# Expert rows gathered in quarter rows and turned by VectorE; expert results added in HBM

## The chip, the cores and the metric

The kernel runs on one core of one Trainium2 chip. The metric is the device time of one execution in microseconds (us); the profile's span runs from the first to the last instruction of one profiled execution. Engines: PE is TensorE (PEld its weight loads), DVE is VectorE, ACT is ScalarE, POOL is GpSimd, SP is the sync engine, which here issues most DMAs (SPq). All data is fp32.

## The reference, cut to what matters

One layer of a hybrid decoder runs over 576 tokens (512 of a prompt, 64 of samples). The change lies in its last part, the mixture of experts, and what follows:

```python
h = RMSNorm(x) * (1 + scale_f) + shift_f
scores = sigmoid(h @ w_router)                      # 64 experts
top_idx = top_k(scores + router_bias, 8)            # 8 experts a token
top_w = scores[top_idx] / sum * 2.5
# rows sorted by expert, each expert padded to blocks of 128 rows
def one_block(args):
    xb, e = args                                    # xb: (128, 1024)
    return swiglu(xb, we_gate[e], we_up[e], we_down[e])   # width 256
y = segment_sum(y_rows * row_w, row_tok) + swiglu(h, ws_gate, ws_up, ws_down)
x = x + gate_f * RMSNorm(y)
```

A token has 8 expert rows, in blocks of 8 different experts. `swiglu(x, wg, wu, wd)` is `(silu(x @ wg) * (x @ wu)) @ wd`. An expert's three matrices are 3 MB.

## The kernel before, in words

Each engine has its own instruction stream, and semaphores order them by hand. After attention, the output projection and the router, each block's table column says for its 128 rows which token it takes (`rowtok`), which of the 4608 token-expert rows it writes (`addrow`) and with which weight (`wtab`). A row that stands for padding has an index out of range, and the DMA skips it. `NBLK` is an upper bound; the data gives 70 blocks here, of 64 experts.

The expert loop handles two blocks in one turn (`Fori(0, rounds)`, 34 turns, with two blocks more behind it). Block b has the buffers j = b mod 2. For each block:

- POOL copies the column of row numbers (`icol`), gathers 128 rows of 4 KB from `h2rows` in HBM into `xg[:, j, :]` by one indirect DMA (L1124), two blocks or more ahead, and later writes the results `yb[:, j, :]` to `yrows` by one indirect DMA (`scatter`, L1148). At the start of each turn `columns(i)` copies the store's row numbers (`scol`, L1138) and weights (`wcol`, L1139) for both blocks.
- PE turns the gathered rows (`turn_rows`, 8 transposes of 128x128, L2563) into banks 0 and 1; ACT (L1435) and DVE (L1959) copy them to `xT`. Then come `gate_up` (8 matmuls of 512 columns), `turn` (2 transposes, L2580) and `down` (4 matmuls of 512 columns into banks 6 and 7).
- ACT and DVE do the SiLU and the product (L1440, L1963), and `result` (L1451, L1969), which scales banks 6 and 7 by `wcol` into `yb`. `down` of the next block waits until `result` has emptied the banks; `result` waits for `columns`.
- SP loads the 3 MB of the expert four ahead (L916, L918, L920) as soon as the last block of the expert in that slot is done (`d_done`).

PE's order in a turn is: `turn(0)`, `gate_up(1)`, `turn_rows(0)`, `down(0)`, `turn(1)`, `gate_up(0)`, `turn_rows(1)`, `down(1)`. A turn of POOL is: `columns`; then for j = 0, 1: gather, scatter; then a wait for both stores (`y_out`).

Behind the loop SP loads, for each of the 5 token tiles, the 8 rows of each token from `yrows` (18.9 MB in all, L969). DVE adds them to the shared expert's output (`summed`, L1991 to L1998), ACT squares and takes the root (L1479, L1484), DVE scales (L2015) and adds to `x1` (L2016), and SP stores (L975, L977).

Ahead of the loop, `block_rows` on PE sums one-hot products into `rowtok`'s bank, DVE makes the tables, and POOL issues the gathers of the first blocks.

Of the kernel before, what the change touches and what calls it, by code (L numbers as in the profile page):

```python
# [14 lines left out]
F32 = mybir.dt.float32  # L15
# [41 lines left out]
def plan():  # L57
# [95 lines left out]
    for key in routing_order():  # L153
# [6 lines left out]
        elif key[0] in ("pos", "cnt", "bexp"):  # L160
            fill(key, "D")
        elif key == ("rows", TILES - 1):
            fill(("rowtok",), "D", 7)
# [6 lines left out]
def routing_order():  # L170
# [17 lines left out]
    out += [("sgu", 4), ("rows", 0)] + down(3) + [("rows", 1), ("rows", 2)] + down(4)  # L188
    return out + [("rows", 3), ("rows", 4), ("bexp",)]
# [108 lines left out]
def consts():  # L298
# [38 lines left out]
    one[:, 3 * P + 45] = rows  # L337
    for g, w in enumerate(POOLW):
# [4 lines left out]
def build(nc, x_prompt, x_sample, cache_b1, cache_b2, cache_b3, cache_c, state_pool, c_prompt, c_sample,  # L343
# [14 lines left out]
    with ExitStack() as ctx:  # L358
# [32 lines left out]
        icol = sb("icol", [P, 2], U32)  # L391
# [8 lines left out]
        pid = misc[:, 45:46]  # L400

# [6 lines left out]
        yrows = nc.dram_tensor("yrows", [TOK * TOPK, D], F32, kind="Internal").ap()  # L408
# [58 lines left out]
        def qm_own(p, kind, b2, h=None):  # L467
# [68 lines left out]
        ytok = [at(n, TOPK * D) for n in (0, TOPK * D, 2 * TOPK * D, A_M, 0)]  # L536
# [40 lines left out]
        t_done, xt_act, xt_dve, gu_done, e_ready, a_ready, at_done, at_ready, d_done, y_act, y_dve = (  # L577
            sem(n) for n in ("t_done", "xt_act", "xt_dve", "gu_done", "e_ready", "a_ready", "at_done",
# [3 lines left out]
        dve_sum = sem("dve_sum")  # L582
        YPARTS = ((0, 4), (4, 6), (6, 8))
        f_in = [[sem(f"f_in{t}_{c}") for c in range(len(YPARTS))] for t in range(TILES)]
# [62 lines left out]
        ohs_used, rowtok_ready = sem("ohs_used"), sem("rowtok_ready")  # L647
        sact = at(A_R + 2760, 256)
# [6 lines left out]
        r0blk = starts[:, 3, :]  # L655

# [20 lines left out]
        def _(sp):  # L677
# [229 lines left out]
            for t in range(TILES):  # L907
                n = parts(t)
                sp.wait_ge(h_ready, TILES + t + 1)
                sp.dma_start(h2rows[toks(t), :], hbuf2[0:n, t % 2, :]).then_inc(h2_out, 16)  # L910
                if t + 1 < TILES:
                    sp.wait_ge(h2_out, 16 * (t + 1))
# [11 lines left out]
            for n in (0, 2, 1, 3):  # L924
                if n == 2:
                    sp.wait_ge(fills_done, INDEX[("sy", TILES - 1, 1)] + 1)
                    wait_emptied(sp, ("saT", TILES - 1))
                if n == 1:
                    sp.wait_ge(fills_done, INDEX[("rowtok",)] + 1)
                expert_weights(n, slice(n, n + 1))  # L930
            for n in range(3):
# [25 lines left out]
            for j in range(2):  # L957
                sp.wait_ge(xg_in[j], 16 * n_pairs + 16)
                sp.sem_inc(slot_freed, 1)
            sp.wait_ge(t_done, 2 * n_pairs)  # L960
# [4 lines left out]
            for t in range(TILES):  # L965
                if t == PT_:
# [1682 lines left out]
```

## Time and profile before

| what | value |
|---|---|
| median of 3 runs | 1850.89 us (1842.18 to 1851.36) |
| profiled execution, own time | 1849.39 us |
| its span | 1847.6 us |
| PE, DVE, ACT, POOL busy | 1665.6, 488.9, 340.4, 269.7 us |
| moved by DMA | 423.45 MB, mean 229 GB/s |
| granted TensorE clock, mean | 0.948 of 2.4 GHz |

A busy share is a mean over stages with different limits. Idle time of an engine that does not bound its stage costs nothing. For a DMA the profile gives the time from its start on the issuing engine to its landing.

### The profile page before, as it was taken

The numbers are of one execution on the slowest core, as the hardware profiler recorded it, in microseconds if no ns is written. First come the engines' busy times: TensorE is split into PE (matmuls) and PEld (weight loads), VectorE is DVE, ScalarE is ACT, GpSimd is POOL, SyncE is SP. The second block draws the span as 40 slices with busy tenths as digits, with TensorE's granted clock in tenths as the row PEclk, the third lists the DMA queues.
The fourth block names the chain that finished last, engine by engine and source line by source line (L and its number), as shares of the span: only waits on it lengthen the run. The fifth ranks groups of instructions, "written<-read, shape, count | busy, mean of one in ns | idle before, by whom it ended". The sixth has DMA issues, their size and how long they took to land.

```text
span 1847.6 us, 22748 instructions
## 1 busy us (share of the span) xinstructions
PE 1665.6 (90%) x7475; PEld 1038.8 (56%) x7476; DVE 488.9 (26%) x1001; ACT 340.4 (18%) x817; POOL 269.7 (15%) x511
## 2 busy tenths in 40 slices
PE   3599998998899899999979999999999999999920
PEld 2277886787677677745544444554444444444410
DVE  1330000257411111136841111111111111111149
ACT  2110000357330000014201111111111111111101
POOL 0120240032000000000011222222222222222200
PEclk7699999999899999999989999999999999999965
DMA  9972569432696952061155778876887788888466
GB/s 286 321 250 33 138 242 336 144 123 97 214 289 228 311 163 76 0 223 39 68 209 206 303 283 329 325 295 228 325 324 269 267 307 321 317 312 315 161 264 230
DMA packets 149263, 423.45 MB, mean 229 GB/s; under 512 B 20782, under 2 KB 86190, under 8 KB 121687
## 3 DMA queue, kind: packets, MB, share of 16 engines
q1 hardware_dynamic: 127091, 340.07, 51.9%
q0 software_dynamic: 22112, 82.54, 12.6%
q8 instruction: 42, 0.69, 0.2%
q14 instruction: 18, 0.15, 0.0%
HBM read 409.38 MB, written 94.60 MB: 273 GB/s over the span
## 4 chain that ended last, share of the span: by engine, by line
PE 81%; SPq 7%; DMA 5%; DVE 3%; issue 2%; POOL 1%; ACT 0%; POOLq 0%; DVEq 0%; ACTq 0%
PE bank L2025 74%; SPq L812 4%; PE bank L2563 3%; DMA arena<-yrows 1%; PE bank L2261 1%; DMA arena<-in_rel_bias 1%; PE bank L2580 1%; PE bank L2202 1%; DMA arena<-in_w_ada 1%; DMA arena<-in_cache_b 1%; SPq L718 1%; SPq L700 1%; SPq L727 1%; DMA arena<-in_w_in 0%; PE bank L2051 0%
## 5 line engine op out<-in xcount | busy, mean ns | idle before, releaser
L2025 PE MATMUL bank<-arena 128*128 (+11 forms) x6244 | 1543.6, 433 | 47.8 <-DMA arena<-in_w_ada 27.9
L2025 PEld LDWEIGHTS bank<-arena 128*128 128x128 f32 (+4 forms) x6244 | 890.0, 177 | 587.7 <-issue 451.7
L1963 DVE TENSOR_TENSOR arena<-bank,arena 128x256 f32<-128x256 f32 x70 | 29.7, 425 | 462.8 <-ACT arena L1440 462.8
L1180 ACT ACTIVATE arena<-bank 128x512 f32<-128x512 f32 (+6 forms) x147 | 72.5, 502 | 325.3 <-PE bank L2025 200.1
L1969 DVE TENSOR_SCALAR arena<-bank,wcol 128x512 f32<-128x512 f32 x70 | 52.5, 750 | 208.4 <-PE bank L2025 128.9
L1440 ACT ACTIVATE arena<-bank 128x256 f32<-128x256 f32 x70 | 26.9, 384 | 419.8 <-PE bank L2025 419.8
L2563 PEld LDWEIGHTS bank<-ident,arena 128*128 128x128 f32 x560 | 73.7, 191 | 44.0 <-issue 33.2
L1148 POOL DMA_INDIRECT yrows<-arena,scol x70 | 70.4, 1005 | 128.0 <-DVE arena L1969 81.9
L1451 ACT ACTIVATE arena<-bank,wcol 128x512 f32<-128x512 f32 x70 | 48.1, 687 | 214.3 <-PE bank L2025 132.6
L1500 DVE COPY arena<-bank 128x512 f32<-128x512 f32 (+6 forms) x59 | 34.6, 591 | 192.3 <-PE bank L2025 145.2
L2563 PE MATMUL bank<-ident,arena 128*128 128x128 f32 x560 | 74.6, 277 | 10.6 <-DMA arena<-h2rows,icol 10.6
L1124 POOL DMA_INDIRECT arena<-h2rows,icol x72 | 74.3, 1031 | 62.4 <-POOL icol L1121 60.5
L1065 POOL DMA_DIRECT2D out<-in_cache_b x24 | 12.1, 516 | 354.0 <-PE bank L2025 353.6
L1313 ACT ACTIVATE arena<-bank 128x288 f32<-128x288 f32 x48 | 19.7, 411 | 229.5 <-PE bank L2025 229.3
L1138 POOL COPY scol<-arena 128x1 uint32 x70 | 12.5, 179 | 274.4 <-DMA yrows<-arena,scol 274.4
L1959 DVE COPY arena<-bank 128x512 f32<-128x512 f32 x70 | 48.4, 692 | 14.2 <-PE bank L2563 10.8
L1435 ACT ACTIVATE arena<-bank 128x512 f32<-128x512 f32 x70 | 41.8, 597 | 53.1 <-PE bank L2563 53.1
L1780 DVE SCALAR_TENSOR_TENSOR arena<-bank,pscale,arena 128x288 f32<-128x288 f32 x16 | 8.3, 518 | 150.8 <-PE bank L2025 150.5
L2580 PEld LDWEIGHTS bank<-ident,arena 128*128 128x128 f32 x140 | 27.4, 196 | 32.7 <-issue 32.5
L1121 POOL COPY icol<-arena 128x1 uint32 (+1 forms) x72 | 13.2, 184 | 197.1 <-PE bank L2563 174.3
L1673 DVE SCALAR_TENSOR_TENSOR arena<-bank,arena 128x256 f32<-128x256 f32 (+1 forms) x40 | 21.7, 542 | 60.5 <-PE bank L2025 39.6
L1275 ACT ACTIVATE arena<-arena,nmx 128x128 f32<-128x128 f32 (+1 forms) x80 | 35.0, 439 | 4.8 <-DVE nmx L1677 3.6
(243 smaller groups left out, 703.2 us busy)
## 6 DMA issues: line engine op xcount, KB each, us to landing
arena<-in_we_gate SPq DMA_DIRECT2D x64, 1024.0 KB, 5.1
arena<-in_we_up SPq DMA_DIRECT2D x64, 1024.0 KB, 7.9
arena<-in_we_down SPq DMA_DIRECT2D x64, 1024.0 KB, 11.2
out<-in_cache_b POOLq DMA_DIRECT2D x8, 4080.0 KB, 16.7
arena<-in_w_ada SPq DMA_DIRECT2D x12, 2048.0 KB, 19.3
arena<-in_cache_b SPq DMA_DIRECT2D x96, 256.0 KB, 5.0
arena<-in_w_in SPq DMA_DIRECT2D x7, 2048.0 KB, 16.0
arena<-in_w_in SPq DMA_DIRECT2D x24, 512.0 KB, 7.1
```

What stands on the lines that cost most here:

```text
L812: sp.dma_start(biasP[:, n, pos:pos + w], bass.AP(tensor=toep.tensor, offset=h * P * GW + off, ap=[[GW - 1, P], [1, w]])).then_inc(biasp_in ...
L1124: pool.indirect_dma_start(xg[:, j, :], None, h2rows, bass.IndirectOffsetOnAxis(ap=icol[:, j:j + 1], axis=0), bounds_check=TOK - 1, oob_is_ ...
L1148: pool.indirect_dma_start(yrows, bass.IndirectOffsetOnAxis(ap=scol[:, j:j + 1], axis=0), yb[:, j, :], None, bounds_check=TOK * TOPK - 1, o ...
L1180: act.activation(out, pick(bank), ACT.Copy).then_inc(emptied["A"], 1)
L1275: ins = act.activation(v, v, ACT.Exp, bias=nmx[:, s % 4, h:h + 1], accum_out=den[:, s % 4, h:h + 1])
L1435: act.activation(xT[:, j, 0:512], psb[0][:, :], ACT.Copy).then_inc(xt_act, 1)
L1451: act.activation(yb[:, j, 0:512], psb[6][:, :], ACT.Copy, scale=wcol[:, j:j + 1]).then_inc(y_act, 1)
L1959: dve.tensor_copy(xT[:, j, 512:1024], psb[1][:, :]).then_inc(xt_dve, 1)
L1969: dve.tensor_scalar(yb[:, j, 512:1024], psb[7][:, :], wcol[:, j:j + 1], None, ALU.mult).then_inc(y_dve, 1)
L2025: return pe.matmul(out, lhsT, rhs, start=first, stop=last)
L2563: ins = pe.transpose(psb[k // 4][:, P * (k % 4):P * (k % 4 + 1)], xg[:, j, k:D:KD], ident[:, :])
L2580: ins = pe.transpose(psb[2 + j][:, k * P:(k + 1) * P], act3[:, 3 * j + 2, k:FF:2], ident[:, :])
```

## The change

Four things are changed together.

1. The gather of a block is four indirect DMAs. `h2rows` is seen as 2304 quarter rows of 1 KB; DMA g fetches for partition 32q + i the quarter q of the row that slot 32g + i of the block stands for. Its indices come from a new table `quads`, made by four small matmuls with 0/1 matrices (`pick`, a POOL copy of the identity's columns) and one DVE pass, in a new bank fill in PE's order.
2. DVE turns each block in one instruction, in squares of 32x32, from `xg` to `xT`. PE's 8 transposes a block and the two copies out of banks 0 and 1 are gone.
3. The stores of the expert results add into `yacc` (576 rows, in HBM), which starts with the shared expert's output. Since a token's rows stand in different blocks, a store waits for the landing of the store before it.
4. Behind the loop `yacc` is loaded (2.4 MB), normed and scaled; `x1`, stored to the outputs ahead of the loop, gets the result by five accumulating DMAs from POOL.

```diff
@@ sync @@
+                to = y_p[0, toks(t), :] if t < PT_ else y_s.rearrange("b t d -> (b t) d")
+                sp.dma_start(to, x1[0:n, t, :]).then_inc(x1_out, 16)
...
-            for n in (0, 2, 1, 3):
-                if n == 2:
-                    sp.wait_ge(fills_done, INDEX[("sy", TILES - 1, 1)] + 1)
-                    wait_emptied(sp, ("saT", TILES - 1))
-                if n == 1:
-                    sp.wait_ge(fills_done, INDEX[("rowtok",)] + 1)
-                expert_weights(n, slice(n, n + 1))
+            expert_weights(0, slice(0, 1))
+            sp.wait_ge(xg_in[0], 64)
+            sp.wait_ge(w_in_slot[0], 48)
+            sp.sem_inc(weights_in, 1)
+            expert_weights(1, slice(1, 2))
...
+            for t in range(TILES):
+                sp.dma_start(yacc[toks(t), :], ysh[0:parts(t), t, :]).then_inc(y_shared, 16)
+            expert_weights(2, slice(2, 3))
+            expert_weights(3, slice(3, 4))
...
             for t in range(TILES):
-                if t == PT_:
-                    sp.wait_ge(dve_sum, 1)
-                for c, (k0, k1) in enumerate(YPARTS):
-                    sp.dma_start(ytok[t][0:parts(t), k0 * D:k1 * D],
-                                 yrows.rearrange("(n k) d -> n (k d)", k=TOPK)[toks(t), k0 * D:k1 * D]
-                                 ).then_inc(f_in[t][c], 16)
+                sp.dma_start(ytok[t][0:parts(t), :], yacc[toks(t), :]).then_inc(f_in[t], 16)
@@ gpsimd @@
             def gather(j, col, ticks):
-                pool.tensor_copy(icol[:, j:j + 1], rowtok[:, col]).then_inc(icol_ready, 1)
+                pool.tensor_copy(icol[:, 4 * j:4 * j + 4].unsqueeze(1), quads[:, col, :]).then_inc(icol_ready, 1)
                 pool.wait_ge(icol_ready, ticks)
                 pool.sem_inc(gather_ticks, 1)
-                pool.indirect_dma_start(xg[:, j, :], None, h2rows,
-                                        bass.IndirectOffsetOnAxis(ap=icol[:, j:j + 1], axis=0),
-                                        bounds_check=TOK - 1, oob_is_err=False).then_inc(xg_in[j], 16)
+                for g in range(4):
+                    pool.indirect_dma_start(xg[:, j, 256 * g:256 * g + 256], None, quarters,
+                                            bass.IndirectOffsetOnAxis(ap=icol[:, 4 * j + g:4 * j + g + 1], axis=0),
+                                            bounds_check=4 * TOK - 1, oob_is_err=False).then_inc(xg_in[j], 16)
             def scatter(i, j):
                 pool.wait_ge(cols_ready, 4 * i + 2 * j + 2)
+                if j:
+                    pool.wait_ge(y_out[0], 16 * i + 16)
                 pool.wait_ge(y_act, 2 * i + j + 2)
                 pool.wait_ge(y_dve, 2 * i + j + 2)
-                pool.indirect_dma_start(yrows, bass.IndirectOffsetOnAxis(ap=scol[:, j:j + 1], axis=0),
-                                        yb[:, j, :], None, bounds_check=TOK * TOPK - 1, oob_is_err=False
-                                        ).then_inc(y_out[j], 16)
+                pool.indirect_dma_start(yacc, bass.IndirectOffsetOnAxis(ap=scol[:, j:j + 1], axis=0),
+                                        yb[:, j, :], None, bounds_check=TOK - 1, oob_is_err=False,
+                                        compute_op=ALU.add).then_inc(y_out[j], 16)
...
             with pool.Fori(0, rounds) as i:
                 columns(i)
                 for j in range(2):
-                    pool.wait_ge(t_done, 2 * i + j + 3)
+                    pool.wait_ge(xt_dve, 2 * i + j + 3)
                     gather(j, bass.ds(2 * i + j + 4, 1), 2 * i + j + 5)
                     scatter(i, j)
-                for j in range(2):
-                    pool.wait_ge(y_out[j], 16 * i + 16)
+                pool.wait_ge(y_out[1], 16 * i + 16)
...
+            for t in range(TILES):
+                pool.wait_ge(f_out, t + 1)
+                pool.dma_start(to, ytok[t][0:parts(t), :], accum_op=ALU.add).then_inc(y_fin, 16)
@@ vector @@
+            def rows_turned(j, count, landed, free):
+                dve.wait_ge(xg_in[j], landed)
+                if free is not None:
+                    dve.wait_ge(gu_done, free)
+                dve.transpose(xT[:, j, :].rearrange("p (c g i) -> p c g i", c=KD, g=4),
+                              xg[:, j, :].rearrange("p (g i c) -> p c g i", g=4, c=KD)).then_inc(xt_dve, 1)
...
             with dve.Fori(0, rounds) as i:
+                rows_turned(0, 2 * i + 3, 64 * i + 128, 2 * i + 1)
                 gated(1, 2 * i + 2)
-                rows_turned(0, 2 * i + 3)
                 result(0, 2 * i + 1, 4 * i + 2)
+                rows_turned(1, 2 * i + 4, 64 * i + 128, 2 * i + 2)
                 gated(0, 2 * i + 3)
-                rows_turned(1, 2 * i + 4)
                 result(1, 2 * i + 2, 4 * i + 4)
...
-            def summed(t):
...
-                    dve.tensor_tensor(x1[0:r, u, :], x1[0:r, u, :], y, ALU.add).then_inc(f_out, 1)
+                    dve.scalar_tensor_tensor(y, y, st, g2mod[0:r, s, :], ALU.mult, ALU.mult).then_inc(f_out, 1)
@@ tensor @@
-                for k in range(KD):
-                    ins = pe.transpose(psb[k // 4][:, P * (k % 4):P * (k % 4 + 1)], xg[:, j, k:D:KD], ident[:, :])
-                ins.then_inc(t_done, 1)
...
+            for g in range(4):
+                ins = mm(bank[:, g * NBLK:(g + 1) * NBLK], pick[:, g, :], rowf, True, True)
+            close(ins)
```

## Rows read from the trace of the kernel before

**Rows 1.** The page's head and the chain that ended last, by engine.

```profile
span 1847.6 us, 22748 instructions
...
PE 81%; SPq 7%; DMA 5%; DVE 3%; issue 2%; POOL 1%; ACT 0%; POOLq 0%; DVEq 0%; ACTq 0%
```

**Rows 2.** Stretch: us, busy (x) of PE, PEld, DVE, ACT, POOL; PEclk, DMA share, GB/s.

```profile
977.80:1758.60 780.80, 780.80 (x2323) 388.54 (x2322) 126.93 (x204) 132.16 (x272) 169.32 (x340) 1.00 0.76 289
1768.70:1847.60 78.90, 0.00 (x0) 0.00 (x0) 61.03 (x51) 8.40 (x17) 0.97 (x1) 0.52 0.75 279
```

**Rows 3.** The chain that ended last, one block (start us, us, what).

```profile
1315.80 3.44 PE bank L2025 x8
1319.23 0.23 PE bank L2580 x2
1319.46 6.87 PE bank L2025 x16
1326.33 0.89 PE bank L2563 x8
```

**Rows 4.** Group by line in the loop: busy us, mean ns | idle before.

```profile
L1969 DVE TENSOR_SCALAR arena<-bank,wcol 128x512 f32<-128x512 f32 x68 | 51.0, 750 | 201.6 <-PE bank L2025 122.0 <-POOL wcol L1139 71.0 <-POOL scol L1138 8.5
```

**Rows 5.** Timeline of part of a turn: POOL, SP and DVE.

```profile
1319.48 0.34 SPq L916 DMA_DIRECT2D arena<-in_we_gate  x1
...
1320.99 1.00 POOL L1148 DMA_INDIRECT yrows<-arena,scol  x1 [2.87 <-DMA yrows<-arena,scol]
...
1330.20 0.18 POOL L1138 COPY scol<-arena 128x1 uint32 x1 [8.21 <-DMA yrows<-arena,scol]
...
1330.79 0.75 DVE L1969 TENSOR_SCALAR arena<-bank,wcol 128x512 f32<-128x512 f32 x1 [2.84 <-POOL wcol L1139]
1330.83 0.19 POOL L1121 COPY icol<-arena 128x1 uint32 x1
1330.90 0.34 SPq L916 DMA_DIRECT2D arena<-in_we_gate  x1
...
1331.87 1.03 POOL L1124 DMA_INDIRECT arena<-h2rows,icol  x1 [0.85 <-POOL icol L1121]
...
1333.20 1.01 POOL L1148 DMA_INDIRECT yrows<-arena,scol  x1 [0.31 <-issue]
```

**Rows 6.** Landings of L1148: all 70 stores; that of 1321.0; that of 1059.1.

```profile
DMA to landing us min/median/max: 3.2/9.1/11.0
...
DMA to landing us min/median/max: 8.7/8.7/8.7
...
DMA to landing us min/median/max: 4.2/4.2/4.2
```

**Rows 7.** The same columns as in Rows 2, while those two stores flew.

```profile
1059.10:1063.30 4.20, 4.20 (x11) 1.90 (x10) 0.00 (x0) 0.00 (x0) 1.02 (x1) 1.00 0.54 191
1321.00:1329.70 8.70, 8.70 (x28) 4.38 (x27) 1.12 (x2) 0.98 (x2) 0.99 (x1) 1.00 0.97 383
```

**Rows 8.** Line L1138 over the span (duration min/median/max, first and last start).

```profile
L1138 POOL COPY scol<-arena x70: 173/179/193, 977.8 to 1758.9; 128x1 uint32 x70
```

**Rows 9.** The chain that ended last, behind the loop.

```profile
1770.36 4.41 DMA yrows<-arena,scol
...
1778.19 26.07 DMA arena<-yrows
```

**Rows 10.** Groups by line behind the loop.

```profile
L2015 DVE SCALAR_TENSOR_TENSOR arena<-arena,stat 128x1024 f32<-128x1024 f32 (+1 forms) x5 | 6.4, 1283 | 0.2
...
L1479 ACT ACTIVATE arena<-arena 128x1024 f32<-128x1024 f32 (+1 forms) x5 | 5.3, 1057 | 60.5 <-DVE arena L1998 60.5
L1484 ACT ACT_TABLE_LOAD x1 | 1.3, 1283 | 0.0
```

**Rows 11.** Landings of DMAs that load `mods` rows, 256 to 512 KB each.

```profile
DMA to landing us min/median/max: 4.2/5.1/5.1
```

**Rows 12.** L1849, DVE reading with a stride: duration ns min/median/max.

```profile
L1849 DVE TENSOR_REDUCE arena<-arena x5: 1020/1029/1033, 844.8 to 896.9; 128x64 f32<-128x512 f32 x4, 64x64 f32<-64x512 f32 x1
```

## What was predicted before the change ran

> **What bounds the kernel now.** I read the chain by engine first: PE makes 81% of a span of 1847.6 us [rows 1]. The windows then split the span. In the 780.8 us of the expert loop PE is busy for all of it at a granted clock of 1.00, that is 2.4 GHz, while DVE, ACT and POOL are busy for 127, 132 and 169 us and the DMA engines for 0.76 of the time; in the last 78.9 us PE does nothing and DVE works for 61.0 [rows 2]. The chain inside one block has four pieces, 3.44 for `down`, 0.23 for `turn`, 6.87 for `gate_up` and 0.89 for the eight row transposes, 11.43 in all [rows 3]. A turn of two blocks takes (1758.9 - 977.8) / 34 = 22.97 us [rows 8], which is twice 11.43 plus a few tenths lost early. So PE bounds the loop and DVE with its loads bounds the tail.
>
> POOL is the engine to look at next. Its busy time is small, but its order is a loop of waits: in rows 5 it starts a store at 1320.99, and its next instruction, `columns` of the next turn, starts at 1330.20, after 8.21 us of waiting for that store. DVE's `result` starts at 1330.79, after `wcol`, and by the groups 71.0 us of the idle time before `result` already ends with `wcol` from POOL [rows 4]. That costs nothing yet, because `down` of the other block comes 6.87 us later.
>
> **What it removes.** Eight transposes a block leave PE, 0.89 us [rows 3]. PE alone would then need 2 x 10.54 = 21.08 us a turn. ACT and DVE lose a bank copy each.
>
> **What DVE gets.** One transpose of 128x1024 a block is not in the trace. A DVE pass of that size takes 1.28 us [rows 10]; one that reads 512 elements with a stride takes 1.03, so 2.06 for 1024 [rows 12]. I take 1.7. Either end lies in DVE's idle time (127 busy of 781 us, [rows 2]). `gated` and `result` are queued behind it on DVE, but its rows were gathered a turn earlier and `xT` is free about ten us before PE wants it. It costs 0; if its gather were late, `gated`, `turn` and PE would be late with it.
>
> **What POOL gets.** Let C be the start of `columns`. By rows 5 the copy of `icol` starts 0.63 later, the gather's DMA 1.67 later; it takes 1.03, and the next DMA follows 0.30 behind. Three more DMAs are 3 x 1.33 = 3.99, so store 0, queued behind them, starts at C + 1.67 + 1.03 + 0.30 + 3.99 = C + 6.99, where now it is C + 3.00. A quarter gather has as many indices as a whole one, so I take 1.03 for it; if the time went by bytes it would be 0.26, and C + 3.9. The gather for j = 1 (6 us) hides behind the flight of store 0.
>
> Store 1 now waits for store 0 to land. From a wait's end to the DMA's start is 0.85 (the gather after its copy, [rows 5]). When store 1 has landed the next turn starts: 1320.99 + 8.7 = 1329.69 against 1330.20, so 0.51 [rows 5, 6]. POOL's turn is one serial chain:
>
> P = 6.99 + 0.85 + 0.51 + L0 + L1 = 8.35 + L0 + L1.
>
> Who waits for it: `result(0)` waits for `columns`, `down(1)` waits for `result(0)`, and behind `down(1)` all of PE. `down(1)` can start at C + 1.4 at the earliest, so a P above 21.08 stops PE.
>
> **The flight of a store, L.** All 70 lie between 3.2 and 11.0 us, median 9.1 [rows 6]. The store at 1321.0 took 8.7 us with the DMA engines at 0.97 of their time and 383 GB/s; that at 1059.1 took 4.2 at 0.54 and 191 GB/s [rows 6, 7]. What differs is the 3 MB of an expert, which SP issues at 1319.48 and 1330.90, 1.5 and 2.3 us ahead of the stores at 1320.99 and 1333.20 [rows 5]. Is it so afterwards too? `down(1)` ends at C + 1.4 + 3.44 = C + 4.8, and its load starts near C + 5.1; `turn`, `gate_up` and `down(0)` put the second load near C + 15.7. Store 0 starts at C + 7.0, store 1 at C + 7.0 + 9.1 + 0.85 = C + 16.9. Both lie 1 to 2 us behind a load again, so I take 9.1 twice, and P = 26.55. Six of 70 blocks bring no load, since there are 64 experts; those stores take 4.2, which takes 0.4 off the mean.
>
> The adding in HBM is in no row. Below it is 0, and no reason makes an adding store cheaper than a plain one. Above, everything behind POOL's own 1.0 us doubles, 3.2 us for a store that flies alone [rows 5, 6]. I take 0.4, nearest to the plain store, which is the only store there is a row of; it cancels the six blocks.
>
> The Trainium skill, page Collectives: The Full Stack, section "Stop ④ — SDMA + CCE: where bytes move and the add happens", says that the unit that adds in the DMA engine makes it read, read, write "with the add free in between". Beside the rows this would be one more pass of 128 rows of 4 KB; at the 383 GB/s of rows 7 an estimate is 1.4 us a store, P = 29.3 and 2011 us. No run of before shows it.
>
> Loop: 34 x (26.55 - 22.97) = +121.7 us. PE's clock: it now waits some 5.5 us a turn. If the granted clock falls to 1.2 GHz then, `down` takes 3.44 longer, which is inside that wait, so 0.
>
> **The tail.** Before: last C to the end is 1847.6 - 1758.7 = 88.9 [rows 1, 8]. After: `result(0)` ends at C + 1.34, store 0 starts at 2.2 and lands with no load beside it in 3.2 [rows 6]; store 1 needs `down(1)` and `result(1)`, about C + 6.4, and lands in 4.4 like the last one now [rows 9], C + 10.8. A first tile of 512 KB is in 5.1 us later [rows 11] instead of the load of 18.9 MB that takes 26.07 of the chain [rows 9]. ACT squares five tiles at 1.06 with one table load of 1.28 [rows 10], some 8.6 with the small ones; DVE's last pass and reciprocal 1.6; POOL's wait 0.85; the last adding store 4.4. Sum 31.4, so -57.5. The adds of DVE, most of its 61.0 us, are gone; the store of `x1` moves ahead of the loop, onto SP's idle queue, at 0.
>
> **The front.** Four small matmuls and one DVE pass come between `rowtok` and the first gather, an estimate of 3 us, and three more DMAs, 4.0. Against them, SP now holds the second expert's load until the first gather has landed, which takes such a flight from about 9 to 4. I take +3, between -3 and +8.
>
> Sum: 1849.4 + 121.7 - 57.5 + 3 = 1916.6. The profiled execution's own time is 1.5 under the median of the runs, so 1918.
>
> **The rivals.**
> A (the forecast): POOL's chain bounds the loop, P from 24.85 to 29.2, 1860 to 2008 us. Chance 0.58.
> B: the stores fly free of the loads or the gathers issue by bytes, and the loop gets faster or nearly so. The phases above are mine, not the trace's. With one store free P = 8.35 + 9.1 + 4.2 = 21.65: 34 x -1.32 = -44.9, 1752 us. With both free PE bounds, P = 21.08, 1732 us. With gathers by bytes P is 23.5, 1814 us. It decides from L0 + L1 = 16.2 down: there P is 24.57, and 34 x 1.60 pays for the tail. For it speaks the 4.2 at 1059.1; against it the median of 9.1. Chance 0.27 that it is more than 0.5% faster. The Trainium skill, page DMA: Bandwidth & Descriptors, section "Anatomy of one DMA — SWDGE (gpsimd) path", gives about 2.0 us plus bytes at 436 GB/s, for 128 rows 3.2 us as an estimate, and would make it 1732; the trace agrees for stores that fly alone and not for the others.
> C: adding is dear. P above 29.2: with 1.6 us a store more, P = 29.75 and 2027 us; with the bound of 3.2, 32.95 and 2136. Chance 0.10.
> D: L0 + L1 within 0.27 us of 16.2, no change. Chance 0.05.
>
> 0.5% of the time, 9.3 us, is about what can be told from no change. Faster 0.27, same 0.05, slower 0.68 (A and C). The range for 8 in 10 runs from 1760, inside B with about 0.10 below it, to 2010, where C begins; A's own range is 1860 to 2008.
>
> **What would show it.** In the profile after: no matmuls of L2563; PE with idle time before `down`, released by DVE's `result`, and that by POOL's copies; `columns` every 26 to 27 us; store 1 starting 0.85 behind the landing of store 0; about 31 us from the last `columns` to the end. The forecast fails if stores land in less than 8.1 us on average, if a quarter gather issues in well under 1 us, or if adding costs more than 2 us.

## The result and the profile after

The changed kernel takes 1983.8 us (median of 4 runs, 1982.19 to 1988.96), the kernel before 1847.7 beside it: a ratio of 1.074, 95% interval 1.071 to 1.078. It is slower, as forecast, and by twice as much: 136 us instead of 67. The profiled execution took 1988.96 us by its own time, with a span of 1987.1. Times and ratios here are of a kernel's fast executions; only e1_plain_stores had slower ones, three of ten, which are left out.

The page of the changed kernel: engines, clock, the chain by engine and by line, and the groups.

```profile
span 1987.1 us, 21942 instructions
...
PE 1682.4 (85%) x6923; PEld 1002.4 (50%) x6924; DVE 522.4 (26%) x969; ACT 295.6 (15%) x747; POOL 536.1 (27%) x733
...
PEclk7699998998999999999899889898989989889896
...
DMA 38%; PE 35%; issue 9%; SPq 7%; POOL 6%; DVE 2%; POOLq 1%; ACT 0%; DVEq 0%; ACTq 0%
...
L2029 PE MATMUL bank<-arena 128*128 (+11 forms) x6252 | 1609.1, 446 | 222.3 <-ACT arena L1458 162.2
...
L1134 POOL DMA_INDIRECT arena<-h2rows,icol x288 | 293.2, 1018 | 128.1 <-issue 66.4
L1988 DVE TENSOR_SCALAR arena<-bank,wcol 128x512 f32<-128x512 f32 x70 | 52.5, 751 | 568.7 <-POOL wcol L1149 435.1
L1977 DVE STREAM_TRANSPOSE arena<-arena 128x1024 f32<-128x1024 f32 x70 | 141.7, 2024 | 60.0 <-DMA arena<-h2rows,icol 46.3
L1161 POOL DMA_INDIRECT yacc<-arena,scol x70 | 113.4, 1620 | 144.9 <-DMA yacc<-arena,scol 116.0
L1464 ACT ACTIVATE arena<-bank,wcol 128x512 f32<-128x512 f32 x70 | 48.1, 687 | 645.1 <-POOL wcol L1149 457.1
...
L1148 POOL COPY scol<-arena 128x1 uint32 x70 | 12.5, 178 | 279.2 <-DMA yacc<-arena,scol 279.1
```

PE had 81% of the chain before [rows 1]; now DMA leads with 38%, and by the page's chain by line 33% of the span is the stores into `yacc`. The last row says where POOL, which issues the stores, stood: 279 us, 8.2 a turn, waiting at the head of a turn for store 1. DVE's `result` waited 435 us for POOL's `wcol`, against 71.0 before [rows 4], and ACT's half of `result` (L1464) 457 us. PE in turn waited 162.2 us for ACT's copy of the turned block (L1458), which is queued on ACT behind that `result`: so POOL's late `columns` reach PE.

The stores' own line in the changed kernel, and the windows of its loop and of a like stretch in the kernel before. The columns are length, busy time and count of each engine, the granted clock, the share of the DMA engines and GB/s.

```profile
L1161 POOL DMA_INDIRECT yacc<-arena,scol x70: 1555/1622/1651, 992.0 to 1954.9; - x70
...
  DMA yacc<-arena,scol: 116.0, 30
...
  DVE arena L1988: 12.1, 2
...
DMA to landing us min/median/max: 3.7/10.5/11.4
```

```profile
1100.00:1700.00 600.00, 489.52 (x1098) 215.28 (x1097) 130.31 (x128) 54.63 (x126) 261.67 (x340) 0.91 0.69 241
```

```profile
1100.00:1700.00 600.00, 600.00 (x1785) 298.52 (x1784) 97.81 (x157) 102.02 (x210) 131.28 (x267) 1.00 0.79 302
```

PE is idle for 18% of the loop, and the DMA engines are less busy than before (0.69 against 0.79): neither is the bound by its rate. One turn of POOL in the timeline, from one `columns` to the next; C is the start of the first `scol` copy in it:

```profile
1409.89 0.18 POOL L1148 COPY scol<-arena 128x1 uint32 x1 [7.76 <-DMA yacc<-arena,scol]
1411.60 1.07 POOL L1134 DMA_INDIRECT arena<-h2rows,icol  x1 [0.86 <-POOL icol L1130]
1412.97 1.00 POOL L1134 DMA_INDIRECT arena<-h2rows,icol  x1 [0.31 <-issue]
...
1416.89 1.62 POOL L1161 DMA_INDIRECT yacc<-arena,scol  x1 [0.31 <-issue]
...
1429.24 1.62 POOL L1161 DMA_INDIRECT yacc<-arena,scol  x1 [4.70 <-DMA yacc<-arena,scol]
1440.45 0.18 POOL L1148 COPY scol<-arena 128x1 uint32 x1 [9.59 <-DMA yacc<-arena,scol]
```

Store 0 starts at C + 7.00, where the prediction had 6.99; store 1 starts when store 0 has landed, and the next turn when store 1 has. The difference of the spans closes. The loop, from first to last C, takes 960.8 us against 780.8, 28.26 a turn against 22.97: +179.9. From the last one to the end are 41.3 us against 88.9: -47.6. The first is at 985.0 against 977.8: +7.2. The sum is +139.5, which is 1987.1 - 1847.6.

### The profile page after: what moved, and what is told of

The parts are those of the page before. It is cut to its first block, busy times and chain, and to the rows that moved or that the text cites. A ratio compares the mean times of both kernels' runs of the same rounds, so it can differ in the third digit from the quotient of the medians.

```text
span 1987.1 us, 21942 instructions
## 1 busy us (share of the span) xinstructions
PE 1682.4 (85%) x6923; PEld 1002.4 (50%) x6924; DVE 522.4 (26%) x969; ACT 295.6 (15%) x747; POOL 536.1 (27%) x733
## 4 chain that ended last, share of the span: by engine, by line
DMA 38%; PE 35%; issue 9%; SPq 7%; POOL 6%; DVE 2%; POOLq 1%; ACT 0%; DVEq 0%; ACTq 0%
DMA yacc<-arena,scol 33%; PE bank L2029 33%; POOL arena L1134 4%; SPq L819 4%; DMA arena<-in_w_in 1%; DMA arena<-in_we_down 1%; PE bank L2265 1%; DMA pscale<-in_pool_scale 1%; PE bank L2206 1%; DMA arena<-in_w_ada 1%; DMA arena<-in_cache_b 1%; SPq L725 1%; SPq L707 0%; DMA mods<-arena 0%; SPq L734 0%
## 5 line engine op out<-in xcount | busy, mean ns | idle before, releaser
L2029 PE MATMUL bank<-arena 128*128 (+11 forms) x6252 | 1609.1, 446 | 222.3 <-ACT arena L1458 162.2
L2029 PEld LDWEIGHTS bank<-arena 128*128 128x128 f32 (+4 forms) x6252 | 920.3, 181 | 845.5 <-issue 707.6
L1134 POOL DMA_INDIRECT arena<-h2rows,icol x288 | 293.2, 1018 | 128.1 <-issue 66.4
L1977 DVE STREAM_TRANSPOSE arena<-arena 128x1024 f32<-128x1024 f32 x70 | 141.7, 2024 | 60.0 <-DMA arena<-h2rows,icol 46.3
L1161 POOL DMA_INDIRECT yacc<-arena,scol x70 | 113.4, 1620 | 144.9 <-DMA yacc<-arena,scol 116.0
L1464 ACT ACTIVATE arena<-bank,wcol 128x512 f32<-128x512 f32 x70 | 48.1, 687 | 645.1 <-POOL wcol L1149 457.1
L1068 POOL DMA_DIRECT2D out<-in_cache_b x24 | 12.1, 512 | 351.2 <-PE bank L2029 350.8
L1148 POOL COPY scol<-arena 128x1 uint32 x70 | 12.5, 178 | 279.2 <-DMA yacc<-arena,scol 279.1
L2586 PEld LDWEIGHTS bank<-ident,arena 128*128 128x128 f32 x140 | 27.0, 197 | 38.0 <-issue 36.3
L1130 POOL COPY icol<-arena 128x4 uint32 (+1 forms) x72 | 32.7, 454 | 30.0 <-DVE arena L1964 24.2
L1003 POOL TENSOR_TENSOR arena<-arena 128x1024 f32<-128x1024 f32 (+1 forms) x5 | 12.6, 2529 | 91.9 <-DVE arena L1561 91.9
L2265 PE MATMUL bank<-ident,arena 128*128 128x128 f32 x216 | 31.7, 295 | 4.1 <-issue 2.6
L1046 POOL MEMSET arena<- 128x3840 f32 (+1 forms) x2 | 6.2, 3086 | 105.2 <-PE bank L2029 105.2
```

Source lines behind the costliest of these rows:

```text
L1130: pool.tensor_copy(icol[:, 4 * j:4 * j + 4].unsqueeze(1), quads[:, col, :]).then_inc(icol_ready, 1)
L1134: pool.indirect_dma_start(xg[:, j, 256 * g:256 * g + 256], None, quarters, bass.IndirectOffsetOnAxis(ap=icol[:, 4 * j + g:4 * j + g + 1], ...
L1161: pool.indirect_dma_start(yacc, bass.IndirectOffsetOnAxis(ap=scol[:, j:j + 1], axis=0), yb[:, j, :], None, bounds_check=TOK - 1, oob_is_er ...
L1464: act.activation(yb[:, j, 0:512], psb[6][:, :], ACT.Copy, scale=wcol[:, j:j + 1]).then_inc(y_act, 1)
L1977: dve.transpose(xT[:, j, :].rearrange("p (c g i) -> p c g i", c=KD, g=4), xg[:, j, :].rearrange("p (g i c) -> p c g i", g=4, c=KD)).then_i ...
L2029: return pe.matmul(out, lhsT, rhs, start=first, stop=last)
```

## The experiments

For each run I read three distances in POOL's timeline, means over turns 3 to 32: from the first `scol` copy of a turn (C) to store 0, from it to store 1, from there to the next C. "Flight" is the trace's median time from the start of a store's DMA instruction to its landing. Times are medians. Each ratio, with its 95% interval, is to the kernel before as run beside that kernel (1847.7 to 1853.9 us). In the flights marked * the profile gives the landing of store 1 alone; the changed kernel's store 1 alone has 10.4, its store 0 10.7.

| run | C to store 0 | to store 1 | to next C | turn | flight | us | ratio |
|---|---|---|---|---|---|---|---|
| before | 3.24 | 10.23 | 9.37 | 22.85 | 9.1 | 1847.7 | 1 |
| changed kernel | 7.01 | 11.47 | 10.04 | 28.53 | 10.5 | 1983.8 | 1.074 [1.071, 1.078] |
| e1_plain_stores | 6.98 | 9.41 | 7.60 | 23.99 | 7.8* | 1832.9 | 0.990 [0.987, 0.993] |
| e2_store_first | 1.97 | 9.75 | 10.55 | 22.27 | 9.5 | 1789.8 | 0.970 [0.964, 0.975] |
| e3b_no_loads | 7.01 | 7.97 | 6.44 | 21.42 | 6.1* | 1783.4 | 0.965 [0.960, 0.969] |
| e4_one_gather | 3.08 | 9.13 | 10.42 | 22.63 | 9.2 | 1798.2 | 0.971 [0.966, 0.977] |
| e5_turns_only | 6.98 | 7.38 | 7.02 | 21.38 | 6.6* | 1798.1 | 0.970 [0.966, 0.973] |
| e6_stores_only | 3.08 | 9.37 | 10.47 | 22.92 | 9.3 | 1810.8 | 0.977 [0.973, 0.980] |
| v1_two_sums | | 10.49 | 10.75 | 21.24 | 10.5 | 1770.8 | 0.958 [0.954, 0.962] |
| v2_two_sums_whole | | 11.23 | 11.61 | 22.84 | 10.6 | 1821.2 | 0.981 [0.976, 0.986] |
| e8_plain_no_loads | 7.05 | 10.36 | 3.64 | 21.06 | 3.2 | 1768.4 | 0.957 [0.952, 0.962] |
| e9_adding_unchained | 7.02 | 7.97 | 8.26 | 23.24 | 9.1 | 1831.4 | 0.989 [0.983, 0.994] |
| e7_plain_output | 7.02 | 11.49 | 10.14 | 28.65 | 10.5 | 1989.2 | 1.076 [1.070, 1.082] |

In the two rows without C the columns are no longer copied at the head of a turn; there the last distance is from store 1 to the next store 0.

**What is adding worth?**

```diff
-    yb[:, j, :], None, bounds_check=TOK - 1, oob_is_err=False,
-    compute_op=ALU.add).then_inc(y_out[j], 16)
+    yb[:, j, :], None, bounds_check=TOK - 1, oob_is_err=False
+    ).then_inc(y_out[j], 16)
```

> The changed kernel with one thing taken away: its block stores overwrite the rows of the sum instead of adding to them (the routed part of the output is then not the reference's); order, waits, bytes and destinations are the same. In the changed kernel a store is on the chain for 10.5 us from its issue to its landing, its instruction takes 1.62 us, and a turn of two blocks takes 28.26 us. Theory A (the surplus over the 9.1 us that I had put in is the adding: a longer instruction and a longer flight): the flight falls to about 9 us and the instruction to 1.0 us, the turn is 28.26 - 2 x 1.4 = 25.5 us, the kernel 1984 - 34 x 2.8 = about 1890 us. Rival B (adding costs nothing, the flight is long because it shares the queues with the expert loads): flight 10.5 us, turn 28.3 us, 1984 us, within 8 us. Rival C (adding is most of the flight, as the small loads of the tail suggest: 4.6 us plain): flight 5 us, turn down to TensorE's 21.1 us, about 1740 us.

The flight fell by 2.6 us, from the 10.4 of store 1 to 7.8, and the turn by 4.5 to 24.0, which is 2.3 a store. With the same waits, bytes and places, stores that overwrite give a kernel 1.0% faster than the one before, 1833 us where theory A had 1890. Theory A holds in kind, and the effect is larger than its 2.8 us a turn; B falls, and C with it. The line of the stores in that run:

```profile
L1161 POOL DMA_INDIRECT yacc<-arena,scol x70: 972/1014/1025, 992.5 to 1805.8; - x70
...
DMA to landing us min/median/max: 3.2/7.8/9.9
```

The instruction itself holds POOL for 1.01 us instead of 1.62.

**What do the four gathers ahead of store 0 cost?** Two runs: the store issued first, and one gather in place of four.

```diff
+    scatter(i, j)
     pool.wait_ge(xt_dve, 2 * i + j + 3)
     pool.sem_inc(gather_ticks, 1)
     gather(j, bass.ds(2 * i + j + 4, 1), 2 * i + j + 5)
-    scatter(i, j)
```

> The changed kernel with, in each half of GpSimd's turn, the block's store issued ahead of the four gathers of the later block; everything is computed as before. Theory A (the turn is GpSimd's serial chain, and the four gathers ahead of store 0 are 4.1 us of it): store 0 starts when the block's result is there or when the columns are copied, about 2.5 us after the turn's start instead of 7.0; the turn is 28.26 - 4.0 = 24.3 us, and the kernel 1984 - 34 x 4.0 = about 1850 us. Rival B (the gathers come later by a store's wait, and the transposes and TensorE behind them then set the turn): the turn keeps 28 us or grows, 1980 us or more. Rival C (the flights stretch because a store now lies beside the loads and the gathers at once): the turn lies between, some 26 us, about 1907 us.

```diff
...
-    for g in range(4):
-        pool.indirect_dma_start(xg[:, j, 256 * g:256 * g + 256], None, quarters, ...)
+    pool.indirect_dma_start(xg[:, j, :], None, h2rows, ...)
...
```

> The changed kernel with one gather of whole rows for each block in place of four gathers of quarter rows; VectorE turns them in the same way, which gives rows in another order than TensorE needs (the routed part of the output is not the reference's). The bytes are the same. Theory A (each indirect DMA instruction costs GpSimd 1.02 us whatever it moves, and three of the four lie on the chain ahead of store 0): store 0 starts 3.05 us earlier, and the turn is 28.26 - 3.1 = 25.2 us, the kernel 1984 - 34 x 3.1 = about 1880 us. Rival B (the stores' flights grow when they begin nearer to the expert loads, or another engine takes over): the gain is under 1 us a turn, over 1950 us. Rival C (128 descriptors of 4 KB are kinder to the queues than 512 of 1 KB, so the flights shorten too): flights under 9.5 us, the turn under 23.5 us, under 1825 us.

With the store first, store 0 starts at C + 1.97 and nothing else of the program is different: 194 us less than the changed kernel and 60 less than the one before. The turn gave 6.3 us where theory A had 4.0: 5.0 of it is the start of store 0, which theory A had at 4.1 because it left out the 0.31 us of issue before each gather, and the flights are 9.5 and not 10.5. B falls, and so does C, which had them stretch. With one gather, store 0 starts 3.93 us earlier, which is three times 1.31 (an instruction of 1.00 and 0.31 of issue). That is 0.9 more than expected, for the issue was left out here too. The distance to store 1 shrank by 2.3 as well, and the turn came to 22.6, so rival C's numbers came (a flight of 9.2, a turn under 23.5, a time under 1825), with A's 3.9 us as the larger part. C's reason, the size of the rows, is not shown by that: in both runs it is the flight of store 0 that shortens, from a median of 10.7 to 8.4 with one gather and to 8.85 with the store first, where the gathers are still of quarter rows, while store 1 keeps 10.1 to 10.2 (10.4 before the edit). Why an earlier store 0 flies shorter stays open. The POOL rows of the run with one gather:

```profile
L1133 POOL DMA_INDIRECT arena<-h2rows,icol x72 | 75.9, 1054 | 62.5 <-POOL icol L1130 59.9 <-issue 2.6
```

A whole row costs POOL 1.05 us an instruction and a quarter row 1.02: with 128 indices in both, the time goes by the instruction and not by the bytes.

**Is the flight the load's doing?**

```diff
...
     sp.sem_inc(slot_freed, 1)
-    expert_weights(n, bass.ds(4 * i + (n + 4), 1))
-    before = (n + 3) % 4
-    sp.wait_ge(w_in_slot[before], 48 * i + (96 if n else 48))
     sp.sem_inc(weights_in, 1)
...
```

> The changed kernel without the loads of expert weights in the loop: only the first four experts are loaded, and every later block multiplies by whatever of them lies in its slot (so the routed part of the output is not the reference's); stores, gathers, waits and arithmetic are as in the changed kernel. Theory A (a store's 10.5 us is its share of the queues beside 6 MB of expert loads a turn... that is, beside the loads): without them the flight falls to the 4 to 6 us that stores take where no load flies (3.7 and 6.1 us in the tail of the changed kernel), the chain to 7.0 + 0.9 + 2 x 5 + 0.5 = 18.4 us, less than TensorE's 21.1 us, so TensorE sets the turn and the kernel takes 1984 - 34 x 7.2 = about 1740 us. Rival B (the flight is the adding's or the indirect DMA's own length): flight 10.5 us, turn 28.3 us, about 1984 us.

> The changed kernel without the loads of expert weights in the loop and with stores that overwrite instead of adding (the routed part of the output is not the reference's). With loads, the flight from the start of the instruction to its landing has a median of 10.5 us adding and 7.8 us plain; without loads adding it is 6.1 us. Theory A (adding has a price of its own, whatever else flies): the plain flight without loads is 6.1 - 2.7 = 3.4 us, at least 2 us under the adding one. Rival B (adding costs by what it collides with; alone it is nearly free): 5.3 us or more, that is, the difference of the instructions' own times, 0.6 us, and little beside. The kernel's time tells little, as TensorE sets the turn at 21.2 us in both: 1775 to 1785 us.

The second run is this edit and the plain stores together. The flights, first adding and then plain:

```profile
L1157 POOL DMA_INDIRECT yacc<-arena,scol x70: 1556/1624/1649, 1019.2 to 1753.6; - x70
...
DMA to landing us min/median/max: 4.4/6.1/6.8
```

```profile
L1157 POOL DMA_INDIRECT yacc<-arena,scol x70: 971/1015/1024, 1012.1 to 1732.9; - x70
...
DMA to landing us min/median/max: 2.5/3.2/4.3
```

With store 1's 10.4 and 7.8 beside loads this is a square of four medians (without loads and adding both stores have 3.2). Adding costs 2.9 us without loads and 2.6 with them; the loads cost 4.3 adding and 4.6 plain. The two prices add up: 3.2 + 2.9 + 4.3 = 10.4. So both "the loads" (theory A of the first run) and "the adding" (A of the second) are true, and rival B falls in both. The turn without loads is 21.4 us adding, and POOL sets it even so: 66 of its 70 stores start behind its own instructions, whose run between the stores takes 7.97 us, and wait for no other engine. PE has only 0.3 us a turn to spare there; plain the turn is PE's 21.06. So theory A's turn, PE's, came in the second run and not in the first. Both lost some 14 us in the first turn (50.3 us against 36.5, and 46.3 against 32.1 with the loads), since my edit makes SP wait for the fourth expert before it lets the loop begin, so their times are less telling than their turns.

**Each side of the change by itself.** One run has the quarter gathers and DVE's transposes with the stores and the tail of before; the other has the adding chain and the short tail with the gather and PE's transposes of before.

```diff
 e5_turns_only
...
-    if j:
-        pool.wait_ge(y_out[0], 16 * i + 16)
-    pool.indirect_dma_start(yacc, ..., compute_op=ALU.add)
+    pool.indirect_dma_start(yrows, ...)
...
 e6_stores_only
...
-    dve.transpose(xT[:, j, :]..., xg[:, j, :]...)
+    ins = pe.transpose(psb[k // 4][...], xg[:, j, k:D:KD], ident[:, :])
+    act.activation(xT[:, j, 0:512], psb[0][:, :], ACT.Copy).then_inc(xt_act, 1)
+    dve.tensor_copy(xT[:, j, 512:1024], psb[1][:, :]).then_inc(xt_dve, 1)
```

> Only the reading side of the change: quarter-row gathers and VectorE's transposes as in the changed kernel, with the stores, their waits and the tail of the kernel before (every store overwrites its own row, and store 1 does not wait for store 0). Runs so far: a turn of the changed kernel is 7.0 us to store 0, 11.5 to store 1, 10.0 to the next turn (28.5 us, turns 3 to 32); with stores that don't add 7.0 + 9.4 + 7.6 = 24.0. Theory A (the turn is GpSimd's serial chain, and the chain of the two stores is what makes it long): store 0 at 7.0 us, store 1 behind the four gathers at about 7.0 + 6.8 = 13.8, its flight 7.8 to 9.1 us, so 21.6 to 22.9 us a turn, near TensorE's own 21.1: with the tail of before and 7 us of front about 1848 + 7 - 34 x 0.6 = 1835 us, between 1810 and 1860. Rival B (the quarter gathers themselves slow the loop, by their 576 more descriptors a block or GpSimd's four issues): 26 us a turn or more, over 1950 us.

> Only the writing side of the change: the gather of whole rows, TensorE's transposes and their copies as before, with the adding stores in a chain, the x1 written early and the short tail of the changed kernel. Theory A (GpSimd's chain sets the turn only where the gathers lie in it): store 0 at 3.2 us as before, the two adding flights together 19.6 us as in the run with one gather, so 22.8 us, just where TensorE's 22.9 us stand already; the loop keeps its time and the tail of 41 us in place of 89 stays as a gain: 1848 - 47 = about 1800 us. Rival B (the flights are those of the changed kernel, 21.5 us together): 24.8 us a turn, about 1865 us. Rival C (the chain of adding stores alone costs what was measured, 5.6 us a turn): 1848 - 47 + 190 = about 1990 us.

Theory A was right in both; the first was 12 us faster than its range, the second 11 us slower than its figure. Rival B of the first falls: four issues and 512 quarter rows a block (384 more than before, not 576) leave a turn of 21.4. Each side alone makes the kernel faster, by 3.0% and by 2.3%; together they make it 7.4% slower. Alone, the reading side puts store 0 at C + 7.0 but has no chain and no adding behind it, and the turn is 21.4. Alone, the writing side has the chain and the adding, 19.8 us of flights and waits, but store 0 starts at C + 3.1, and the 22.9 of its turn is just what PE needs with its transposes. The windows of the two, the reading side first:

```profile
1100.00:1700.00 600.00, 595.15 (x1464) 270.06 (x1463) 177.97 (x170) 76.28 (x170) 312.17 (x455) 1.00 0.84 318
```

```profile
1100.00:1700.00 600.00, 597.13 (x1773) 296.53 (x1772) 97.44 (x157) 101.39 (x210) 161.50 (x260) 1.00 0.86 300
```

PE is busy for over 99% of both stretches.

**Adding without the chain.** The fourth corner: odd blocks add into a second tensor, so the wait between the stores goes, and the turn's end waits for both.

```diff
-    if j:
-        pool.wait_ge(y_out[0], 16 * i + 16)
...
-    pool.indirect_dma_start(yacc, ...)
+    pool.indirect_dma_start(yacc1 if j else yacc, ...)
...
+    # after the loop, on DVE: ytok[t] += ytok1[t], the rows of yacc1
```

> The changed kernel with one wait less: odd blocks add into a second sum that starts at zero, so store 1 need not wait for store 0; the order of the gathers, the columns at the turn's start and the two waits at its end stay, and VectorE adds the two sums at the end. It is the fourth corner of a square: chained and adding 28.5 us a turn, chained and plain 24.0, unchained and plain 21.4. Theory A (the wait of store 1 is worth the rest of store 0's flight behind the four gathers): store 1 at 7.0 + 7.95 = 14.95 us, its flight 10.5 us or less, so 25.0 to 25.4 us a turn: 34 x 3.3 = 110 us under the changed kernel, about 1880 us. Rival B (two flights that overlap stretch each other): 27 us a turn or more, over 1930 us. Rival C (flights shorten where they no longer meet the expert loads): near 22 us, about 1790 us.

The turn is 23.2 us, between A and C; the four gathers hold store 1 at 7.97 behind store 0, as A said, and the last distance fell to 8.3 where A had 10, since store 1 flies for 7.6 us here (store 0 for 10.8). B falls. By turns the square reads: chained and adding 28.5, chained and plain 24.0, unchained and adding 23.2, unchained and plain 21.4 (that one writes to `yrows`). The wait for store 0 is worth 5.3 us where stores add and 2.6 where they don't; adding is worth 4.5 where they are chained and 1.9 where they aren't. The last corner lies only 0.3 us above PE's 21.06, so it could not have come much lower.

**The last stores.**

```diff
...
-    dve.scalar_tensor_tensor(y, y, st, g2mod[...], ALU.mult, ALU.mult).then_inc(f_out, 1)
...
-    pool.dma_start(to, ytok[t][0:parts(t), :], accum_op=ALU.add).then_inc(y_fin, 16)
+    link(dve.scalar_tensor_tensor(y, y, st, g2mod[...], ALU.mult, ALU.mult))
+    dve.tensor_tensor(x1[0:r, u, :], x1[0:r, u, :], y, ALU.add).then_inc(f_out, 1)
+    sp.dma_start(to, x1[0:parts(t), t, :]).then_inc(kv_out, 16)
```

> The changed kernel with its last step as before: VectorE adds x1 and SyncE stores the output plainly, in place of GpSimd's five direct DMAs that add to the x1 written before. Theory A (the last adding store is 13.3 us from its issue to the end of the span, a plain one about 4.4 us as in the kernel before, and one more addition costs VectorE 1.2 us): the end comes 7.5 us earlier, about 1976 us; the loop is the same. Rival B (the 13 us are not the adding but what a store of the output takes at the end of this kernel): the end stays within 1 us or is 1 us later.

The time moved by nothing that can be told. The end of the timeline of the changed kernel and of this run:

```profile
1972.22 1.28 DVE L2020 SCALAR_TENSOR_TENSOR arena<-arena,stat 64x1024 f32<-64x1024 f32 x1
1973.79 0.86 POOL L1182 DMA_DIRECT2D out<-arena  x1 [0.51 <-DVE arena L2020]
```

```profile
1981.74 1.28 DVE L2016 SCALAR_TENSOR_TENSOR arena<-arena,stat 64x1024 f32<-64x1024 f32 x1
1983.05 1.22 DVE L2017 TENSOR_TENSOR arena<-arena 64x1024 f32<-64x1024 f32 x1
```

The price of theory A is right: from the last adding store to the end are 1987.1 - 1973.8 = 13.3 us, from the end of DVE's last addition to the plain end 1987.6 - 1984.3 = 3.3. Its gain is not, because DVE's passes follow one another at 2.7 us a tile instead of 1.44, five times over. From the last C the tail is 38.7 us and not 41.3; a loop 1.5 us longer over its 34 turns and a first C 1.7 us later eat that. So B's time came and not A's 1976, but not for B's reason.

**A version that beats both.** Two sums, no wait between the stores and none at the turn's end: each store waits for the one two blocks before, `scol` is copied just ahead of it and the next `wcol` just behind, and the output is stored plainly. The second run is the same with the reading side of before.

```diff
+    pool.wait_ge(y_out[j], 16 * i)
+    pool.tensor_copy(scol[:, j:j + 1], rowtok[:, col]).then_inc(cols_ready, 1)
     ...
+    pool.indirect_dma_start(yacc1 if j else yacc, ..., compute_op=ALU.add)
+    pool.tensor_copy(wcol[:, j:j + 1], wtab[:, following]).then_inc(w_ready, 1)
-    pool.wait_ge(y_out[1], 16 * i + 16)
```

> The changed kernel with its chain taken apart: even blocks add into one sum in HBM, odd blocks into a second one that starts at zero; a store waits for the store two blocks earlier alone, the columns are copied just ahead of their use, VectorE adds the two sums at the end, x1 is added there too and the output is stored plainly. Theory A (nothing but the chain held TensorE): GpSimd has 2 x (5.3 + 1.6 + about 1) = 16 us of work a turn and waits for nothing late, so TensorE sets the turn at 21.1 to 21.4 us; front 8 us, tail 41 - 9 + 5 = 37 us: 1848 + 8 - 52 - 34 x 1.6 = about 1750 us. Rival B (flights that overlap share the queues and grow, the gathers with them, so that the rows come late): turn over 22.5 us, over 1790 us. Rival C (expert loads set the turn at some 5.7 MB each): no faster than the run with the store ahead of the gathers, 1790 us.

> The same two sums, with the reading side of the kernel before (one gather of whole rows, TensorE's transposes): what the new turn of rows is worth once the chain is gone. Theory A (TensorE sets the turn in both): 22.9 us a turn here against 21.2 there, so 1848 - 52 = about 1797 us, some 50 us above the other. Rival B (quarter gathers cost as much in flights as the 16 transposes cost TensorE): the two are within 10 us of one another.

Theory A holds in the turns, and B and C fall. The stores' line and the window of the first:

```profile
L1169 POOL DMA_INDIRECT yacc<-arena,scol x70: 1575/1616/1645, 993.8 to 1721.7; - x70
...
  DVE arena L2008: 193.1, 70
...
DMA to landing us min/median/max: 6.1/10.5/11.9
```

```profile
1100.00:1700.00 600.00, 596.37 (x1469) 271.34 (x1468) 176.50 (x170) 75.44 (x169) 349.98 (x452) 1.00 0.90 318
```

The flight is 10.5 us, as in the slow kernel; the DMA engines are busier (0.90); and no store waits for one any more, all 70 wait for DVE's result. A long flight costs nothing when nobody stands behind it. The turn is 21.2 us, the kernel 4.2% faster than before and 213 us faster than the changed one. The same with PE's transposes is 22.8 a turn and 50 us slower, as A said: that is what the reading side of the change is worth. Both came in over my sums, by 21 and 24 us. Part is the tail, which I had put 4 us under the changed kernel's 32.2 us from the last store and which takes 39.3 and 38.2. In the second it is also the front (first store at 999.8, against 989.8 before), for which I had put nothing; in the first, 8 us are the distance of the median from the profiled execution (1762.8).

## Why the prediction was right in its sign and short in its size

**The forecast's mechanism, rival A, is what happened.** POOL's turn is serial, P = 8.35 + L0 + L1. Its constants measured 7.0 us to store 0, 1.0 (median) from the landing to store 1 where I had 0.85, and 0.5 to the next turn.

**L, the mis-sized term.** I took 9.1 us twice, P = 26.55. The mean turn is 7.02 + 10.06 + 1.35 + 9.34 + 0.49 = 28.26: the flights average 9.7, and the mean of the middle gap is 1.35, mostly because store 1 of the first turn waited 10.66 us for DVE's result. Of the 34 x (28.26 - 26.55) = 58 us that the loop was over, 41 are the flights. Two errors of opposite sign are in them. The adding got 0.4, "nearest to the plain store"; it is 2.6 to 2.9 by the flights and 2.3 by the turn, near the upper bound of 3.2 that the same paragraph had worked out by doubling what lies behind POOL's own 1.0 us in a store of 4.2. And the plain flight in this order is 7.8, not 9.1. The adding was priced near zero, at the low end of its bounds, for no better reason than that only the plain store stands in a row.

**That the time stayed inside the range is luck.** With adding at 2.3 in place of 0.4 and the plain flight as I had it, P is 26.55 + 2 x 1.9 = 30.35 and the time 2047 us, above the range and in rival C. The shorter plain flights, which I had not foreseen, kept it inside. Of the prediction's own signs of failure one came true: adding costs more than 2 us. And of the signs of being right two missed: `columns` comes every 28.3 us and not 26 to 27, and the end is 41.3 us behind the last C and not 31. A third held in part: PE does wait before `down`, but what ends the wait is ACT's copy behind ACT's `result`, and not DVE's `result`.

The Trainium skill, page Collectives: The Full Stack, section "Stop ④ — SDMA + CCE: where bytes move and the add happens", has the add "free in between" a second read and the write. The estimate made from it, 1.4 us, gave the prediction its 2011 us; the runs here show 2.9 us for a lone store of 512 KB, twice that estimate, and the measurement decides. The prediction's sums for dearer adding are also too high in themselves: they put the new price on top of the 9.1, which holds 0.4 for adding already. In its place, 1.4 us gives P = 28.5 and 1984 us, and the bound of 3.2 gives 32.15 and 2109. That 1984 is the measured time is a coincidence, as adding cost more and the plain flight less.

**Rival B** had stores that fly free of loads. They don't: with loads removed the flight falls by 4.3 us. Had adding cost nothing, its number would have come, though: plain stores in a chain make a turn of 24.0 us, under the 24.57 where B begins, and the kernel wins by 1%. **Rival C** was right on what adding costs and wrong on the sum, since plain flights were shorter than I had them; P stayed under its 29.2. The page DMA: Bandwidth & Descriptors of the Trainium skill, section "Anatomy of one DMA — SWDGE (gpsimd) path", gave an estimate of 3.2 us a store; that is the median without loads and without adding, to the tenth, and less than half of the 7.8 beside loads.

**PE at 21.08** was right (21.06 where nothing else binds). **DVE's transpose** takes 2.02 and not 1.7, near its upper bound, and is off every chain: the kernel with two sums has it and PE's turn. **A quarter gather at 1.03** is 1.02, plus 0.31 of issue, as taken. **The clock** at 0: the granted clock in the loop fell to 0.91 of 2.4 GHz, so PE ran part of it at 1.2 GHz: in the turn shown, the `down` that starts at 1411.33 behind PE's wait takes 5.14 us and not 3.44 [rows 3], with a granted clock of 0.66 from 1410 to 1415:

```profile
1411.33 5.14 PE L2029 MATMUL bank<-arena 128*128 x8 [2.63 <-ACT arena L1458]
```

For the time 0 was right, since POOL's stores waited 116.0 us for a store and 12.1 for DVE, of which 10.66 in the first turn.

**The tail** gained 47.6 us and not 57.5. By its steps: store 1 landed at C + 12.8 (10.8 forecast), ACT's first square began at 16.4 (15.9), the last DVE pass ended at 27.7 (26.1), and then the last adding store took 13.3 where I had put 0.85 and 4.4. That price came from plain stores too. **The front** cost 7.2 and not 3, inside its bounds.

So the 1916.6 us forecast for the profiled execution lacked 58 in the loop, 10 in the tail and 4 in the front, which makes 1989, and it took 1988.96. The median of the runs, 1983.8, lies 5 us under it.

## What to carry to other kernels

When two edits each lengthen the same serial chain of a side engine, price them together: either alone may stay under the bound of the busiest engine and win, and both together lose more than the two had gained. Before adding in HBM, make sure that nothing waits for the store right away; a second sum and a store that waits only for the one two blocks before turned a loss of 7% into a gain of 4%. On an engine that issues transfers in order, issue the one with a waiter first: this alone was worth 194 us here.

## What the runs showed of the hardware

- An indirect store of 128 rows of 4 KB that adds in HBM holds POOL for 1.62 us (plain 1.01) and lands after 6.1 us (plain 3.2) with no loads about, after 10.4 (plain 7.8) beside expert loads of 3 MB; these are medians of store 1.
- Five direct stores of 256 to 512 KB that add, issued 1.2 to 1.5 us apart, take 5.5 to 11.1 us to land, and the end of the kernel came 13.3 us after the start of the last, which took the 11.1; a plain end came 3.3 us after the last pass.
- An indirect gather costs POOL 1.02 us an instruction for rows of 1 KB and 1.05 for rows of 4 KB, with 0.31 between two.
- DVE turns 128x1024 fp32 values in squares of 32 in 2.02 us.
- Plain stores beside loads took 8.9 us in the kernel before and 6.6 with the reading side changed (medians of store 1), at nearly the same DMA share (0.79 and 0.84). The place of the store relative to gathers and loads differs; which of them makes the 2.3 us was not tried and stays open.
